# Seven quarter products for eight in a transformer's projections, weight sums on GpSimd, and an eleventh expert slab loaded ahead

**Profile.** How to read it: one execution, slowest core, us unless ns; L and a number is a source line. 1 busy time by engine, 2 the same in 40 slices (tenths; PEclk the granted TensorE clock), 3 DMA queues, 4 the chain that set the end, 5 groups by cost and what they waited for, 6 DMA issues and landing times.

```text
span 2176.4 us, 23317 instructions
## 1 busy us (share of the span) xinstructions
PE 2067.1 (95%) x9698; PEld 1292.6 (59%) x9698; DVE 806.1 (37%) x1717; ACT 291.6 (13%) x576; POOL 0.2 (0%) x4
## 2 busy tenths in 40 slices
PE   8999999999999999999999998888999999998788
PEld 5666668888888888866744333333557634433333
DVE  3443533455322255535452322212265432222212
ACT  1222321000100000032311000000224101000000
POOL 0000000000000000000000000000000000000000
PEclk9999999999999999999999999999999999999999
DMA  8333344488744488743479999999934599999997
GB/s 321 117 116 121 145 163 177 158 306 302 273 155 147 162 306 302 262 165 126 177 304 425 428 427 426 428 427 427 399 133 162 215 415 419 429 426 428 428 428 319
DMA packets 117574, 625.38 MB, mean 287 GB/s; under 512 B 5728, under 2 KB 8416, under 8 KB 85344
## 3 DMA queue, kind: packets, MB, share of 16 engines
q1 hardware_dynamic: 116464, 619.06, 71.4%
q10 hardware_dynamic: 1008, 4.87, 0.6%
HBM read 622.86 MB, written 1.05 MB: 287 GB/s over the span
## 4 chain that ended last, share of the span: by engine, by line
PE 80%; DMA 15%; DVE 3%; ACT 1%; issue 1%; SPq 0%; DVEq 0%
PE ps L1998 15%; PE ps L2556 13%; PE ps L2073 12%; PE ps L2035 10%; PE ps L2594 8%; DMA ring<-in_w_up 8%; DMA arena<-in_w_up 7%; PE ps L2239 5%; PE ps L2232 3%; PE ps L2389 2%; PE ps L2126 1%; PE ps L2574 1%; DVE arena L1820 1%; PE ps L2531 1%; PE ps L2096 1%; PE ps L2116 1%
## 5 line engine op out<-in xcount | busy, mean ns | idle before, releaser
L1998 PE MATMUL ps<-hT,ring 128*128 128x256 f32 x1408 | 309.8, 381 | 3.6 <-ACT tmp L803 2.4
L1998 PEld LDWEIGHTS ps<-hT,ring 128*128 128x128 f32 x1408 | 268.0, 191 | 41.8 <-issue 3.1
L2073 PE MATMUL ps<-ring,hT 128*128 128x384 f32 x768 | 257.8, 490 | 2.4 <-DMA ring<-in_a_wqkv 2.4
L2556 PE MATMUL ps<-ring,hT 128*64 128x512 f32 x608 | 204.4, 640 | 46.5 <-DMA arena<-in_w_up 18.5
L2035 PE MATMUL ps<-arena,ring 128*128 128x256 f32 x1024 | 224.7, 379 | 0.0
L2035 PEld LDWEIGHTS ps<-arena,ring 128*128 128x128 f32 x1024 | 193.6, 189 | 28.0
L2073 PEld LDWEIGHTS ps<-ring,hT 128*128 128x128 f32 x768 | 143.1, 191 | 94.2 <-DMA ring<-in_a_wqkv 3.0
L2556 PE MATMUL ps<-ring,tmp 128*64 128x512 f32 x608 | 187.4, 592 | 0.0
L2594 PE MATMUL ps<-ring,arena 128*64 128x512 f32 x640 | 170.9, 599 | 11.8 <-DMA ring<-in_w_down 9.0
L2556 PEld LDWEIGHTS ps<-ring,hT 128*64 128x64 f32 x608 | 61.0, 146 | 168.9 <-issue 160.9
L2556 PE MATMUL ps<-arena,hT 128*64 128x512 f32 x320 | 152.2, 619 | 0.0
(11 more groups left out here) (362 smaller groups left out, 2080.6 us busy)
## 6 DMA issues: line engine op xcount, KB each, us to landing
ring<-in_mlp_w SPq DMA_DIRECT2D x32, 2048.0 KB, 13.0
ring<-in_w_gate SPq DMA_DIRECT2D x30, 2048.0 KB, 35.1
ring<-in_w_up SPq DMA_DIRECT2D x30, 2048.0 KB, 35.6
arena<-in_w_mod SPq DMA_DIRECT2D x24, 2048.0 KB, 9.8
ring<-in_w_down SPq DMA_DIRECT2D x24, 2048.0 KB, 36.8
arena<-in_w_gate SPq DMA_DIRECT2D x20, 2048.0 KB, 31.0
arena<-in_w_up SPq DMA_DIRECT2D x20, 2048.0 KB, 33.0
ring<-in_a_wqkv SPq DMA_DIRECT2D x24, 1536.0 KB, 6.3
```

The source lines that it names most:

```text
L1998: e = te.matmul(out[:, j, :], w[:, k, c0 + 128 * j:c0 + 128 * j + 128], src[:, k, :], start=(k == order[0]), stop=(k == order[-1]))
L2073: e = te.matmul(bank(r)[:, 0:WIDTH_A], h3[:, k, r * P:(r + 1) * P], weights[:, k, :], start=(k == HEAD_ORDER[0]), stop=(k == HEAD_ORDER[-1]))
L2556: e = te.matmul(bank(b)[SB * h:SB * h + SB], xs(k)[:, col:col + SB], slabs.tile(m + h).rearrange("p (k n) -> p k n", k=KD)[:, k, :], start ...
```

**Starting point.**

- three timed runs: 2180.89 us median (2176.53 to 2181.89)
- span of the profiled execution: 2176.4 us
- TensorE matmul busy: 2067.1 us (95%)
- TensorE weight loads busy, overlapping: 1292.6 us (59%)
- VectorE, ScalarE busy: 806.1 us (37%), 291.6 us (13%)
- GpSimd busy: 0.2 us, 4 instructions
- chain that ended last: PE 80%, DMA 15%, DVE 3%, ACT 1%
- mean granted clock of TensorE: 0.989
- one expert slab: 2048 KB

**Reference program.**

```python
def first_block(x, ...):
    for i in range(2):
        y = rms_norm(h, norm1[i])
        y = mixer_a(y, ...) if i == 0 else mixer_b(y, ...)   # dilated attention (q, k, v of 3 groups x 16 heads), then a gated convolution
        h = h + y
        h = h + mlp_sq_relu(rms_norm(h, norm2[i]), mlp_w1[i], mlp_w2[i])

def mlp_sq_relu(h, w1, w2):                                  # w1 1024 x 4096, w2 4096 x 1024
    return jnp.square(jax.nn.relu(h @ w1)) @ w2

def second_block(x, c, ...):
    for l in range(2):
        mod = silu(c) @ w_mod[l] + b_mod[l]                  # 1024 x 6144
        ...                                                  # retention, differential attention, gated linear attention
        idx, gates = route(h2, router_w, router_b)           # 2 of 32 experts for each token
        y = moe(h2, idx, gates, w_gate[l], w_up[l], w_down[l])
        x = x + gt2 * y
```

**Modification.** Two matrices are cut into quarters, and the product is made of seven products of quarters for eight, with sums of quarters before and after (Winograd's form of Strassen's scheme). It is used for six of the eight hidden products of both MLPs (128 columns to a matmul for 256) and for v in seven of the eight rounds of attention (192 columns for 384). Partial sums stay in a PSUM bank while ScalarE copies them out between products; VectorE joins the quarters. VectorE sums the quarters of the tokens, and those of v's weights; for the MLPs' weights GpSimd, which had no work, does that. In the MLP's loop VectorE now runs both `modulate` before the join. In the expert stage slab 7 has a new place in the space of `hT`, `tmp` and `ysb`, behind the first 128 slots' inputs, whose layout changes for it (`xs`), and slab 10 gets the place that 7 had: eleven slabs have a place for ten. Some semaphores are merged to free names.

```diff
-BESIDE = {2: SPARE, 3: FAR, 5: TABLE, 7: NEAR}
+ONCE = POOL
+CUT = 3 * SLAB // 4
+BESIDE = {2: SPARE, 3: FAR, 5: TABLE, 7: ONCE, 10: NEAR}
...
-HEAD_ORDER = (0, 2, 4, 6, 1, 3, 5, 7)
+HEAD_ORDER = tuple(range(KD))
...
+    w_sum = [spare[:, 1024 * n:1024 * n + 1024].rearrange("p (k f) -> p k f", k=4) for n in range(3)]
+    seven_a, seven_c, seven_b = [ps[:, b, 0:S].rearrange("p (k t) -> p k t", k=2) for b in (4, 5, 6)]
...
@@ SyncE, expert stage
-                load_rest(7)
+                load_rest(10)
                 load_slabs((8, 9))
-                for m in range(POOL, MIDDLE * GROUP_SLABS, 2):
+                sp.wait_ge(x_summed, lay * 2 + (FIRST_NORM + 2))
+                n, src = slab(7)
+                ring.wait_free(sp, n)
+                for part, cols in zip(ring.tile(n), (slice(0, CUT), slice(CUT, SLAB))):
+                    sp.dma_start(part, src[:, cols]).then_inc(landed[ONCE], 16)
+                load_slabs((11,))
+                for m in range(POOL + 2, MIDDLE * GROUP_SLABS, 2):
                     load_slabs((m, m + 1))
...
@@ ScalarE, MLP
                 for jj in range(3):
-                    relu(2 + jj, n + 3 + 2 * jj, i, i * 3)
+                    for q, (e, src) in enumerate(((0, seven_a), (2, seven_c), (1, seven_a), (3, seven_a))):
+                        act.wait_ge(s_product, i * 12 + (4 * BY_SEVEN + 24 * l + 4 * jj + q + 1))
+                        partial(e, src)
+                    ring.wait_done(act, n + 3 + 2 * jj, i)
+                    act.wait_ge(act_ready, i * 3 + (8 * l + 2 + jj))
+                    sc.activation(quarters[:, 2:4, 0:P], seven_a, ACT.Copy).then_inc(relu_ready, 1)
...
@@ GpSimd
+        def weight_sums(l, slab, i):
+
+            ring.wait_landed(pool, slab, i)
+            ring.wait_done(pool, slab - 2, i)
+            w = wcols(slab)
+            a11, a12, a21 = w[:, 0:4, 0:S], w[:, 4:8, 0:S], w[:, 0:4, S:2 * S]
+            own.step(gp.tensor_tensor(w_sum[0], a21, w[:, 4:8, S:2 * S], ALU.add))
+            own.inc(gp.tensor_tensor(w_sum[1], w_sum[0], a11, ALU.subtract))
+            own.step(gp.tensor_tensor(a21, a11, a21, ALU.subtract))
+            own.step(gp.tensor_tensor(w_sum[2], a12, w_sum[1], ALU.subtract))
+            pool.sem_inc(w_summed, 1)
...
@@ VectorE, MLP
+            def joined(jj, slab, i):
+
+                quarters = tmp_a.rearrange("p (k t) -> p k t", k=4)
+                ring.wait_done(dve, slab, i)
+                dve.wait_ge(s_copied, i * 12 + (4 * BY_SEVEN + 24 * l + 4 * jj + 4))
+                own.inc(ve.tensor_tensor(quarters[:, 0:2, 0:P], seven_b, seven[0], ALU.add))
+                own.inc(ve.tensor_tensor(quarters[:, 0:2, P:S], seven_c, seven[1], ALU.add))
+                own.step(ve.tensor_tensor(quarters[:, 2:4, P:S], seven[2], seven[3], ALU.add))
+                dve.wait_ge(relu_ready, i * 3 + (8 * l + jj + 3))
+                ring.wait_done(dve, n + 2 * jj, i)
+                ve.scalar_tensor_tensor(out=act3[(2 + jj) % 3], in0=tmp_a, scalar=0.0, in1=tmp_a, op0=ALU.max,
+                                        op1=ALU.mult).then_inc(act_ready, 1)
...
                 for jj in range(3):
                     modulate(2 * jj, i)
-                    squared(2 + jj, i, i * 3)
                     modulate(2 * jj + 1, i)
+                    joined(jj, n + 3 + 2 * jj, i)
...
@@ VectorE, attention
+                if 0 < c < KD:
+                    join_v(c)
+                if c == 0:
+                    row_sums()
+                if c + 1 < KD:
+                    weight_sums(c + 1)
...
@@ TensorE, MLP
+            def hidden_by_seven(jj, slab, i):
+
+                ring.wait_landed(pe, slab, i)
+                pe.wait_ge(relu_ready, i * 3 + (8 * l + jj + 2))
+                pe.wait_ge(s_summed, BY_SEVEN + l + 1)
+                pe.wait_ge(w_summed, i * 3 + (6 * l + jj + 1))
+                pe.wait_ge(act_ready, i * 3 + (8 * l + jj + 2))
...
+                def product(out, left, right, start=False):
+
+                    for o in range(2):
+                        for k in range(4):
+                            e = te.matmul(out[:, o, :], left[:, k, P * o:P * o + P], right[:, k, :],
+                                          start=(start and o == 0 and k == 0), stop=False, skip_group_check=True)
+                    return e
+                copied = 4 * BY_SEVEN + 24 * l + 4 * jj
+                product(seven_a, a[0][0], b[0][0], start=True).then_inc(s_product, 1)
+                product(seven_c, w_sum[0], h_sum[0], start=True).then_inc(s_product, 1)
+                pe.wait_ge(s_copied, i * 12 + (copied + 1))
+                product(seven_a, w_sum[1], h_sum[1]).then_inc(s_product, 1)
+                product(seven_b, a[0][1], b[1][0], start=True)
+                pe.wait_ge(s_copied, i * 12 + (copied + 3))
+                product(seven_a, a[1][0], h_sum[2]).then_inc(s_product, 1)
+                product(seven_c, w_sum[2], b[1][1])
+                pe.wait_ge(s_copied, i * 12 + (copied + 4))
+                product(seven_a, a[1][1], h_sum[3]).then_inc(slab_done, 1)
...
                 for jj in range(3):
-                    hidden(2 + jj, n + 3 + 2 * jj, i, i * 3)
+                    hidden_by_seven(jj, n + 3 + 2 * jj, i)
                     down(1 + jj, n + 4 + 2 * jj, i, i * 3)
...
@@ TensorE, attention: project_v(c, 4) and (c, 5) for project(c, 4) and (c, 5) from the second round on
+                if i == 4:
...
+                    product(outs[0], x[0][0], w[:, 0:4, 0:HALF_A], start=True).then_inc(s_product, 1)
+                    pe.wait_ge(unit_read, n)
+                    pe.wait_ge(q_gained, 4 * c + 4)
+                    product(outs[2], x_sum[0], t[0], start=True).then_inc(s_product, 1)
+                    pe.wait_ge(s_copied, 4 * (c - 1) + 1)
+                    product(outs[0], x_sum[1], t[1]).then_inc(s_product, 1)
+                    pe.wait_ge(s_copied, 4 * (c - 1) + 2)
+                    product(outs[2], x_sum[3], w[:, 4:8, HALF_A:]).then_inc(half_done, 1)
+                else:
+                    pe.wait_ge(s_copied, 4 * (c - 1) + 3)
+                    product(outs[0], x_sum[2], w[:, 0:4, HALF_A:]).then_inc(s_product, 1)
+                    product(outs[1], x[0][1], w[:, 4:8, 0:HALF_A], start=True)
+                    pe.wait_ge(s_copied, 4 * c)
+                    product(outs[0], x[1][1], v_last(ring.tile(slab))).then_inc(slab_done, 1)
```

More of the change, by code:

```diff
@@ L148, in slab_slots @@
         else:
-            free = [s for s in last if s < SLOTS or m >= POOL and (s != TABLE or m < HOME_SLABS - POOL)]
+            free = [s for s in last if s < SLOTS
+                    or s < ONCE and m >= POOL and (s != TABLE or m < HOME_SLABS - POOL)]
             s = min(free, key=lambda s: last[s])
@@ L368, in program @@
     tok_eps = take(NT)
+    v_part = [take(HALF_A) for _ in range(4)]
     cos_a, sin_a = [const_a[:, ca_c[n][0]:ca_c[n][1]].rearrange("p (r d) -> p r d", r=NT) for n in ("cos_a", "sin_a")]
@@ L371, in program, with by_four, v_last @@
     gain_a = const_a[:, ca_c["gain_a"][0]:ca_c["gain_a"][1]].rearrange("p (w n) -> p w n", w=2)
+    def by_four(a):
+        return a.rearrange("p (k n) -> p k n", k=4)
+    x_sum = [by_four(tmp[:, 512 * n:512 * n + 512]) for n in range(4)]
+    v_sum = [[by_four(spare[:, 2048 * c + 768 * n:2048 * c + 768 * n + 768]) for n in range(2)] for c in range(2)]
+    def v_last(slab):
+        return by_four(slab[:, KD * WIDTH_A:KD * WIDTH_A + 4 * HALF_A])
     modcols = arena[:, ARENA - 96:ARENA].rearrange("p (l n) -> p l n", l=DEPTH)
@@ L415, in program @@
     angles_d = take(2 * NT * 8).rearrange("p (n t) -> p n t", n=2)
-    pos_i, pos_f, ang, turns_, wrap = [take(S + NT) for _ in range(5)]
+    positions = take(5 * (S + NT))
+    pos_i, pos_f, ang, turns_, wrap = [positions[:, (S + NT) * n:(S + NT) * n + S + NT] for n in range(5)]
     pos_i = pos_i.bitcast(I32)
     mod_slots = [arena[:, base2 + 3072:base2 + 3072 + SLAB], take(SLAB)]
+    w_sum = [spare[:, 1024 * n:1024 * n + 1024].rearrange("p (k f) -> p k f", k=4) for n in range(3)]
+    h_sum = [a.rearrange("p (k t) -> p k t", k=4) for a in (
+        spare[:, 3072:3584], spare[:, 3584:4096], tmp_b[:, 0:512], tmp_b[:, 512:1024])]
+    seven = [positions[:, S * n:S * n + S].rearrange("p (k t) -> p k t", k=2) for n in range(4)]
     take = carve2()
@@ L529, in out_2 @@
         return chunks(WOUT_BANK[o // 2], 2)[:, o % 2, :]
+    seven_a, seven_c, seven_b = [ps[:, b, 0:S].rearrange("p (k t) -> p k t", k=2) for b in (4, 5, 6)]
     def chunks(b, n):
         return bank(b, (n + 1) // 2)[:, 0:n * S].rearrange("p (k t) -> p k t", k=n)
-    landed = [sem(f"slab_landed_{i}") for i in range(POOL)]
+    landed = [sem(f"slab_landed_{i}") for i in range(POOL + 1)]
     slab_done = sem("slab_done")
@@ L540, in program @@
     beside = {SPARE: spare, TABLE: const_t, NEAR: near, FAR: far}
-    ring = Slabs([ring_sb[:, s, :] for s in range(SLOTS)] + [beside[s] for s in range(SLOTS, POOL)],
```

(97 more changed lines are left out.)

90 lines of the change are left out of this document (61 added, 29 removed).

**Forecast.** TensorE was taken to bound the first two blocks, weight transfers the late part of each expert stage. Gains of 7, 7 and 10 us, together 24, less perhaps 4 for waits, gave 2160 us, range 2149 to 2180.

**Outcome.** New time over old: 0.9876, so faster.

The changed kernel takes 2152.74 us (median of four runs, 2148.92 to 2156.03), beside 2180.62 us for the kernel before (four runs now, 2176.53 to 2181.89): ratio 0.9876, 95% interval 0.986 to 0.9893. It is 28 us faster. The two profiled executions differ by 24.3 us (span 2152.1 us after, 2176.4 us before, which was at the low end of its runs; the one after lay 1 us above its median).

| stretch, us | before | after | difference |
|---|---|---|---|
| start and attention | 360.04 | 353.39 | -6.65 |
| first MLP | 226.86 | 219.02 | -7.84 |
| convolution block | 128.29 | 128.30 | 0.0 |
| second MLP and the norm behind it | 219.89 | 213.24 | -6.65 |
| mixers of the first layer | 172.20 | 172.19 | 0.0 |

What follows compares the result with a forecast made beforehand.

Steps and rivals of the forecast that it cites:

- the MLPs' twelve hidden products: In the MLPs: seven quarter products take each hidden product from 13.81 to about 13.2 us, 7 us over the twelve.
- v in seven rounds of attention: In attention: a v projection falls from 2 x 5.16 to 9.35 us, 1 us each, 7 us over seven.
- the eleventh slab: Before the experts: 2.1 MB loaded early takes 4.9 us from the transfer-bound stretch, 10 us over two layers.
- waits that the new order might bring: Between products, copies and joins: waits give back perhaps 4 us of the 24 us gained.
- the right worry: In the MLPs: GpSimd and VectorE block one another, additions take 4.5 us, about 2205 us; chance one in eight.

**Why the prediction was right, and which of its terms were off.**

The prediction was 2160 us (2149 to 2180), the time is 2152.7 us. Its sum was 7 us from the MLPs' twelve hidden products, 7 us from v in seven rounds of attention, 10 us from the eleventh slab, less 4 us for waits that the new order might bring. It named the right cause, TensorE's shorter work where TensorE sets the pace. But the hidden products were worth twice their term and the slab less than half of its own, so that the errors partly cancelled: that the time fell into the range is in part luck.

**The main cause: TensorE, which runs without a gap through the MLPs and the attention (26.37 of 26.37 us in an MLP period, 39.00 of 39.00 us in a round), has less to do there.** A hidden product of an MLP falls from 13.81 to 12.50 us, twelve times: 15.7 us. A round of attention falls from 38.82 to 37.61 us, seven times: 8.5 us. With the MLPs' products whole again, and all else as in the changed kernel, the time rose by 12.4 us by the medians, 15 us by the ratios to the kernel before, to 2165.18 us; with v whole again by 8.8 us, to 2161.56 us. By the traces the two parts are 24.2 of the 28 us; by the timed runs they are 21 us by the medians and 25 by the ratios.

**The hidden product was mis-sized.** The forecast took 0.118 us for a record of 128 columns, from a stretch of 32 records in the expert stage, and came to 13.2 us and 0.6 us gained. In a run of 112 records one takes 0.1116 us. The short stretch carried some 0.2 us that do not repeat with each record, and over 32 records that counts. (Another stretch of 32 records of the same line, in the trace of the kernel before, took 3.58 us for 3.77, which would have given 0.112. What the 0.2 us are no run shows.) So the gain was twice the forecast. It still is not the eighth that the count of multiplications promises: 13.81 x 7/8 would be 12.08 us. Half the columns cost a little more than half the time, 0.1116 us against 0.2158 / 2 = 0.1079.

**v was sized well.** Forecast 9.35 us for a v projection by interpolation, 9.10 measured, a gain of 1.2 us a round for 1.

**The waits that were to cost 4 us did not come.** In the twelve hidden products and in the seven rounds TensorE shows no wait for a copy, a sum or a join. Two stretches of the profiled execution are longer than before, both at a lower granted clock of TensorE. At the start it is 1.9 us: the first 16 records of the first projection take 7.12 us for 5.43, at a clock of 0.80 to 0.86 for 1.00. The clock of the start varies: in the seven traces the second round begins between 61.1 and 63.3 us, and at 61.4 in one with the same products for v. In the second MLP and the norm behind it, six products shorter by 1.31 us should leave 212.0 of the 219.9 us, and 213.2 are left. The norm runs 7 us at a mean granted clock of 0.55, where the kernel before had 0.76, so more of it fell to the lower level, 1.2 GHz. This came in all five traces whose MLPs have the quarter products (clock 0.54 to 0.57, 213.0 to 213.7 us) and in neither with whole ones (0.76). So it goes with the quarter products and is a small cost of theirs on the path, 1.0 to 1.6 us; why the clock falls there is not shown.

**The step that failed is the eleventh slab: forecast 10 us, measured about 4 and not clear of zero.** With ten slabs ahead again the kernel took 2156.4 us, 3.7 us more than with eleven by the medians and 4.4 by the ratios, whose intervals overlap. The slab did come early, as said: in the 10 us before the first expert product the transfers moved 323 GB/s for 113. The forecast took it that a slab fewer to carry makes the stage shorter by that slab's 4.9 us, since the transfers set its end. But a slab can be loaded only into a free place, and the places come free as TensorE uses them up. With the additional slab there, the transfers catch up with TensorE: 80 to 100 us into the stage they ran at 370 GB/s where the kernel before had 427, because the next slab waited for a place until TensorE had finished with the slab in it:

```profile
1152.46 0.43 SPq L668 DMA_DIRECT2D ring<-in_w_gate  x1
1168.06 0.33 SPq L668 DMA_DIRECT2D arena<-in_w_up  x1
```

These are two successive issues on SyncE's queue in the changed kernel: 15.6 us apart, and the second comes just as TensorE ends the product that frees the place (at 1168.03 us). The kernel before issued the same slab at the same point of its stage, 81.9 us in; but it still had transfers in flight then: 430 GB/s in the 4 us before that issue and 422 in the 4 us behind it, where the changed kernel had 385 and 262. In the first 100 us of the stage the changed kernel moved 38.1 MB, the kernel before 39.8 (the windows' GB/s times their length): 1.7 of the 2.1 MB gained was given back. With ten slabs ahead in the changed kernel the rate there was 430 GB/s again and the first layer's stage 450.16 us, where eleven gave 450.03. With nine ahead the stage was 454.70 us. So in the first layer a slab fewer costs a slab's time and a slab more gains none: with ten, TensorE and the transfers were in balance. In the second layer eleven gave 443.6 to 445.7 us, ten 446.8 to 448.7, nine 449.1, and the profiled difference of 3.1 us comes from there. But it goes with TensorE's granted clock: both executions with ten slabs lost 1.7 us to a lower clock early in that stage (15.70 us for 14.00 in one group of products) and 1.7 us near its end (8.75 and 8.80 us for 7.11), and the changed kernel lost neither. Two other kernels with eleven slabs that lost the first took 445.7 us. At the same clock -0.6 to 1.3 us are left for the slab.

**GpSimd was the right worry, and it had 3.2 us to spare.** The forecast feared additions of 4.5 us that miss the 13.87 us of the down product before. They take 2.35 to 3.33 us, 10.5 us together, and are done 3.2 us before they are needed. The Trainium skill (GPSIMD Engine Reference, section "Elementwise — side-by-side cycle accounting") gives 4497 ns for a float32 addition of 2048 elements; half of that, an estimate of 2.25 us for 1024, comes near the 2.35 us of the shortest addition in the trace.

**GpSimd and VectorE do block one another, but not on the path.** Beside GpSimd's additions VectorE's join of 128x256 from SBUF took 1.92 us instead of 0.42, the square of 128x1024 3.08 instead of 1.23, and a scaling of 128x512 2.58 instead of 0.49; a join of the same size with an operand in PSUM took 0.42 us either way. The Trainium skill (SBUF — State Buffer, section "Who interferes with whom") says that a VectorE instruction with two SBUF inputs contends with a GpSimd instruction that reads SBUF, and that whichever issues first has the shared ports for the whole instruction. The join and the square agree: the join ends 0.3 us behind GpSimd's first addition, and GpSimd's third, begun while the square ran, takes 3.33 us where the first took 2.35. With the four additions on VectorE itself, and GpSimd idle, VectorE was busy 21.33 us of the 26.37 us period; with GpSimd to help, 23.95. Taking 4.9 us of work off VectorE made its other instructions 7.5 us longer. The time was the same, 2152.9 and 2152.7 us, because TensorE sets the period in both. So moving the sums to GpSimd, which the change names, is worth nothing here; the gain is the seven products for eight.

**What to carry to other kernels.**

Price a shorter matmul by long runs of its shape, not by a short stretch: here 32 records made the forecast of the main term's gain half of what it was. A transfer that is moved ahead shortens a stage only if there are free places for what follows it; count, at the point where the stage changes from TensorE's pace to the transfers', whether the queue runs dry. Before calling VectorE relieved by GpSimd, compare its busy time both ways: here it was busy 23.95 us of a period with GpSimd's help and 21.33 without. Before putting a few us between two executions down to a change, compare the granted clock in the stretch that differs: here it carried 1.7 us twice.

**What the runs showed of the hardware that was not expected.**

- Float32 records of 128 x 128 weights on 128 columns follow each other at 0.1116 us, though a weight-load record takes 0.19 us: the records of successive weight loads overlap. They fill the whole of such a product, 12.50 of 12.50 us, where they filled 12.16 of 13.81 us with 256 columns; whether the columns or the weight loads set the 0.1116 us no run here shows. 256 columns take 0.2158 us, 192 columns 9.10 / 56 = 0.1625 us.
- A TENSOR_SCALAR of 128x512 with only one tensor input took 2.58 us beside GpSimd's addition for 0.49 us alone, by the factor the most of all; no transpose and no reduction ran beside GpSimd, so nothing is shown for those. The Trainium skill (SBUF — State Buffer, section "Who interferes with whom") names tensor_scalar among the operations that can take the shared ports in a two-port mode; whether this one ran in such a mode no run here shows.
